# Starting the two-row modulation tiles three hidden blocks later in the first feed-forward stage

### Which function is being tuned?

```python
def swiglu(h, w_gate, w_up, w_down):
    return (jax.nn.silu(h @ w_gate) * (h @ w_up)) @ w_down
...
    x = x + swiglu(rmsnorm(x, ffn_norm[i]), w_gate[i], w_up[i], w_down[i])
...
    sh1x, sc1x, g1x, sh2x, sc2x, g2x = jnp.split((jax.nn.silu(c) @ w_ada[l] + b_ada[l])[:, None, :], N_MOD, axis=-1)
    sh1c, sc1c, g1c, sh2c, sc2c, g2c = jnp.split(jax.nn.silu(c_ctx) @ w_ada[l] + b_ada[l], N_MOD, axis=-1)
...
    hc = _modulate(_rms_norm(ctx, norm1_g[l]), sh1c, sc1c)
...
    hx = _modulate(_rms_norm(x, norm1_g[l]), sh1x, sc1x)
```

### Which lines change?

The list of the first feed-forward stage gives tile j - 3 to block j, for blocks 3 to 18, instead of tile j to block j, for blocks 0 to 15. The tiles keep their order, their contents and their arithmetic. The tiles of the second feed-forward stage stay where they are.

```diff
 MODS_AFTER, MOD_ORDER = {}, []
 for _l, _j in ((_l, _j) for _l in range(2) for _j in range(FC)):
     if _l == 0:
-        _now = [_j] if _j < CTX_MODS else []
+        _now = [_j - 3] if 3 <= _j < CTX_MODS + 3 else []
     else:
         _now = [len(MOD_ORDER) + _i for _i in range(2 if _j % 2 and _j > 2 else 1)]
     MOD_ORDER += _now
```

### What does the profiler show before the change?

How to read it: one execution, slowest core, us unless ns; L and a number is a source line. 1 busy time by engine, 2 the same in 40 slices (tenths; PEclk the granted TensorE clock), 3 DMA queues, 4 the chain that set the end, 5 groups by cost and what they waited for, 6 DMA issues and landing times.

```text
span 1181.6 us, 21814 instructions
## 1 busy us (share of the span) xinstructions
PE 1148.1 (97%) x8998; PEld 1100.3 (93%) x8998; DVE 832.9 (70%) x1291; ACT 618.1 (52%) x933; POOL 149.2 (13%) x111
## 2 busy tenths in 40 slices
PE   8999899999999999999999999999999989999996
PEld 6989899999988899999999798988999978999995
DVE  5767588878675756877777775677546767767675
ACT  5655444445666655444444764755447454455553
POOL 0002101010100003110100000000000033444441
PEclk9999999999999999999999999999999989999998
DMA  8645478776534344888888545354235543555540
GB/s 314 230 143 181 157 246 286 245 256 200 168 117 147 125 167 136 286 279 278 282 267 271 209 134 171 120 166 160 92 108 176 180 161 126 181 184 176 193 142 36
DMA packets 60322, 221.36 MB, mean 187 GB/s; under 512 B 6736, under 2 KB 6992, under 8 KB 59840
## 3 DMA queue, kind: packets, MB, share of 16 engines
q1 hardware_dynamic: 59760, 218.53, 56.1%
q10 hardware_dynamic: 288, 1.05, 0.3%
q0 software_dynamic: 176, 0.39, 0.1%
HBM read 218.90 MB, written 1.05 MB: 186 GB/s over the span
## 4 chain that ended last, share of the span: by engine, by line
PE 89%; DVE 6%; ACT 3%; issue 1%; DMA 1%; SPq 0%; POOL 0%; ACTq 0%; DVEq 0%
PE PS L359 25%; PE PS L361 24%; PE PS L360 24%; PE PS L364 15%; ACT w_hi L850 2%; DVE w_lo L1330 1%; DVE PS L1928 1%; DMA ARENA<-memT 1%; DVE SQ L1363 1%; DVE H_lo L1373 0%; PE PS L613 0%; ACT ARENA L947 0%; DVE Y_lo L1369 0%; DVE ARENA L1956 0%; DVE ARENA L1363 0%
## 5 line engine op out<-in xcount | busy, mean ns | idle before, releaser
L1330 DVE TENSOR_TENSOR w_lo<-raw,w_hi 128x1024 fp32r<-128x1024 f32 x325 | 398.2, 1227 | 180.2 <-ACT w_hi L850 179.6
L850 ACT ACTIVATE w_hi<-raw 128x1024 fp32r<-128x1024 f32 x356 | 372.2, 1055 | 148.7 <-PE PS L361 122.7
L359 PE MATMUL PS<-Y_hi,w_hi 128*128 128x256 f32 x1240 | 356.9, 288 | 10.0 <-DVE Y_lo L1369 3.2
L360 PE MATMUL PS<-Y_lo,w_hi 128*128 128x256 f32 x1240 | 352.1, 284 | 0.0
L361 PE MATMUL PS<-Y_hi,w_lo 128*128 128x256 f32 x1240 | 352.1, 284 | 0.0
L359 PEld LDWEIGHTS PS<-Y_hi,w_hi 128*128 128x128 f32 x1240 | 238.8, 193 | 17.2 <-issue 8.1
L360 PEld LDWEIGHTS PS<-Y_lo,w_hi 128*128 128x128 f32 x1240 | 239.2, 193 | 0.4 <-issue 0.2
L361 PEld LDWEIGHTS PS<-Y_hi,w_lo 128*128 128x128 f32 x1240 | 239.0, 193 | 0.0
L359 PE MATMUL PS<-H_hi,w_hi 128*128 128x256 f32 x768 | 220.3, 287 | 4.6 <-DVE H_lo L1373 1.0
L360 PE MATMUL PS<-H_lo,w_hi 128*128 128x256 f32 x768 | 217.3, 283 | 0.0
L361 PE MATMUL PS<-H_hi,w_lo 128*128 128x256 f32 x768 | 217.2, 283 | 0.0
(11 more groups left out here) (233 smaller groups left out, 1362.8 us busy)
## 6 DMA issues: line engine op xcount, KB each, us to landing
raw<-stream SPq DMA_DIRECT2D x404, 512.0 KB, 4.2
ARENA<-memT SPq DMA_DIRECT2D x2, 512.0 KB, 7.6
X<-xT SPq DMA_DIRECT2D x1, 1024.0 KB, 11.2
ARENA<-ctxT SPq DMA_DIRECT2D x1, 1024.0 KB, 5.8
ARENA<-memT SPq DMA_DIRECT2D x1, 1024.0 KB, 7.9
outT<-ARENA SPq DMA_DIRECT2D x2, 512.0 KB, 2.6
CROW<-c_rows SPq DMA_DIRECT2D x1, 512.0 KB, 10.0
ARENA<-c_rows SPq DMA_DIRECT2D x1, 512.0 KB, 12.5
```

Of the source, the lines that this page charges most:

```text
L359: pe.matmul(o, wh, xh, start=start, stop=False, skip_group_check=True)
L360: pe.matmul(o, wh, xl, start=False, stop=False, skip_group_check=True)
L850: act.activation(w_hi[n % RING][:], raw[at][:], ACT.Copy).then_inc(*mark("hi", n))
L1330: dve.tensor_tensor(w_lo[n % RING][:], raw[raw_of("slot", n)][:], w_hi[n % RING][:], ALU.subtract).then_inc(*mark("lo_dve", n))
```

### What were the times without the change?

| | before |
|---|---|
| median of 3 runs | 1184.32 us (1183.39 to 1185.36) |
| the profiled execution | 1182.95 us, span 1181.6 us |
| PE busy | 1148.1 us, 97% |
| DVE busy | 832.9 us, 70% |
| ACT busy | 618.1 us, 52% |
| POOL busy | 149.2 us, 13% |
| mean granted TensorE clock | 0.991 |

### What was predicted before the run?

The prediction took TensorE to bound the kernel. A late loss of 4.4 us less an early gain of 2.6 us gave 1.8 to 2 us more: 1186.2 us, range 1184.0 to 1188.4.

### Did it help?

New time over old: 1.0022, so close to no change.

| | before | changed |
|---|---|---|
| median of 20 runs | 1184.24 us (1182.38 to 1185.36) | 1186.41 us (1184.3 to 1189.62) |
| ratio | | 1.0022, 95% interval 1.0015 to 1.0028 |
| span of the profiled execution | 1181.6 us | 1185.4 us |
| mean granted TensorE clock in it | 0.991 | 0.990 |

The account below looks back on a forecast made before the run.

Parts of the forecast that it names:

- both early waits go away: Near the stage's start: without the first two modulation tiles ahead of gate products, TensorE's 1.30 and 0.96 us waits vanish.
- restarts: Near the stage's start: restarting the matmul pipeline after the early waits, counted with them in the 2.6 us gained.
- the wait of 0.96 us: Near the stage's start: TensorE waits 0.96 us for what must be block 1's low half, emptying block 3's banks.
- VectorE falls behind in blocks 16 to 18: Beside the memory norm, 3 x 2.4 = 7.2 us more makes VectorE need 30.9 us where TensorE needs 25.9.
- nearly all work: Blocks 16 to 18 before the change: VectorE's 23.6 us from one gate product to the third after it is nearly all work.
- the lag shows as one wait near block 19 and one for block 21's low half: Low-half weight tiles about 1.7 us late near block 19; block 21's low half 4.4 us too late, that 1.7 included.
- nothing after the stage gives this back: After the first feed-forward stage: none of the 4.4 us late loss is recovered.
- The slack that absorbs part of the lag: Blocks after the late tiles: VectorE waits, such as 0.52 us at 293.60, absorb some 1.3 us of the 7.2 us.
- strongest way to a better end: Between weight tiles and block 21's low half: more slack keeps the late wait under 1.5 us, giving about 1183 us.

### Why was the prediction right?

**The main cause of the measured +2.17 us.** VectorE cannot carry a two-row modulation tile (two passes of dot products, 2.4 us) and the memory norm (side work of this stage, beside its blocks 16 to 18) in the same hidden block at TensorE's pace. For each block TensorE waits on VectorE for the low halves of its weight tiles and of its hidden product. In blocks 16 to 18, where three of the moved tiles now stand, it needs 31.08 us and TensorE 25.9 us. TensorE then waits 1.45 us near block 19 and 2.55 us ahead of the stage's last weight tile. (The stage is the first feed-forward stage, timed from its first matmul to that of its last weight tile.) With the dot products of the three late tiles cut to 16 columns, their loads left in place, the kernel took 1181.66 us against 1183.59 us before, so without that work the change is a gain. With all tiles in their old places and only as much VectorE work added in blocks 16 to 18, it took 1188.03 us, 4.4 us more. The late loss, 4.7 us of the stage, outweighs the early gain, 2.8 us, and both are waits of TensorE.

**That both early waits go away: right, a little undersized.** The prediction took TensorE's 1.30 and 0.96 us waits near blocks 2 and 3 for the price of the first two modulation tiles, and 2.6 us as the gain with restarts. After the change neither is there. With the late dot products cut short, and so without late waits, the stage took 188.26 us against 191.07: 2.8 us. The restarts cost 0.5 us, then, where the prediction had 0.3 us, for which it showed no row.

**That the wait of 0.96 us, called "issue" by the profile, was for the low half of block 1's hidden product: borne out.** It ended at 144.94 us, just after that low half's operation (144.41 us, 0.42 us long), and it went away in every kernel in which no modulation tile stood ahead of block 1's gate product, the one with the tiles a single block later among them.

**That VectorE falls behind in blocks 16 to 18: right.** Forecast were 30.9 us for its three blocks against TensorE's 25.9; it took 290.05 - 258.97 = 31.08 us. **One reading beneath it was wrong:** the 23.64 us that it took before were called nearly all work, and 4.3 us of them were idle. The forecast held all the same, since this idle time is three waits of 1.43 to 1.44 us in which ScalarE first works on VectorE's own gate product; they were there again in the changed kernel and absorbed nothing. That had not been looked at, so this step was right by some luck.

**That the lag shows as one wait near block 19 and one for block 21's low half: right in place, the sum a little short.** TensorE's pace for it, 2.88 us a weight tile, holds, though the matmul at 315.02 us that the prediction calls a restart has no idle time before it. The first was forecast at 1.7 us and is 1.45 us of idle time; the two together were forecast at 4.4 us. The late work put in alone lengthened the stage by 195.79 - 191.07 = 4.7 us. The low half of block 21 came 6.04 us later there, where 5.9 us was forecast. It had been ready 1.47 us early, and TensorE started 0.15 us behind it, a term that the prediction did not have: 6.04 - 1.47 + 0.15 = 4.72 us. Since gain and loss were each undersized by 0.2 to 0.3 us, the errors cancelled and the net came out close, by luck in that much: 1.8 to 2 us forecast, 1.95 us in the stage, 2.17 us by the medians.

**That nothing after the stage gives this back: borne out, as far as two traces show.** From the matmul of the stage's last weight tile to the end of the span it was 869.5 us before, and 872.1 and 870.5 us in two traces of the changed kernel.

**The slack that absorbs part of the lag: nearly right.** It was read as 1.3 us of waits of VectorE behind block 18, and 1.47 us by which block 21's low half was early. From block 19's gate product to block 21's low half VectorE took 310.26 - 286.45 = 23.81 us before and 312.70 - 290.05 = 22.65 us after, so it made up 1.16 us. By this slack one collision of a modulation tile with the memory norm, 2.4 us, should be free, and a second should cost about 2 us. With the tiles one block later the kernel took 1181.27 us, 2.3 us less than before, and had no late wait. With the tiles two blocks later it took 1182.92 us, not clearly less than before, with late waits of 0.30 and 1.63 us and a stage 2.3 us longer than with one.

**The forecast's strongest way to a better end**, more slack than the rows show, did not happen: of a lag of some 7.4 us VectorE made up 1.16 us, less than the 1.3 us read. The chances gave most, 0.50, to a change within 0.2%, and 0.42 to a slower kernel by more; the measured change lies on that border, 0.22% by the ratio and 0.18% by the medians.

**What the prediction did not have: the clock.** It counted waits only. In one trace of the changed kernel the granted clock fell to the lower level (1.2 GHz) for some 3.4 us behind the 2.55 us wait, and the work up to the next stage took 1.5 us longer; in a second trace of the same kernel, with a wait of 2.54 us, it stayed at 2.4 GHz. With 18 matmuls put into the wait the kernel took 1185.23 us, against 1185.51 us without them, so the medians do not hold the whole 1.5 us; a few tenths they cannot tell.

### What carries over to other kernels?

Work that is off the critical path still has places that are cheap and places that are dear: compare, block by block, the time that the helping engine needs with the time that the bounding engine needs, and look at what else starts in those blocks. A move that frees the start of a stage and loads its end can be worth making by one place and be a loss by three, so a series of small shifts tells more than the whole move. Where an engine's own waits and the earliness of its last result can be read, their sum is an estimate of the lag that it may take without cost: 2.8 us read here, 1.16 + 1.47 = 2.63 us measured. Only waits for work that does not hang on the engine itself count. VectorE's 1.43 us waits behind its own gate products stayed, however late it was.

### What did the hardware show that was not expected?

The same wait of TensorE, 2.55 us and 2.54 us in two executions of one kernel, was followed once by a granted clock of 0.79 over the 8 us around it and once by 1.00. In the kernel with the late work alone, a wait of 2.54 us was followed by matmuls 0.21 us apart and a granted clock of 0.79 over those 8 us too, and with a shorter one of 1.63 us (tiles two blocks later) the clock stayed full, in the one trace of it. That makes single profiled spans misleading by most of what the change is worth: the first pair of them differed by 1185.4 - 1181.6 = 3.8 us, the medians by 2.17 us, 1.6 us less. The Trainium skill, page "TensorE: Matmul & The Clock Gate", section "Part 1: The HAM clock gate (the "warmup" mystery)", says that the gate's own timing runs free of the kernel, so that one kernel can meet it differently from run to run. The two traces, 0.79 and 1.00 behind waits of the same length, agree with that.
